# Head norms in two batches of eight, transposed decays and beta behind the inverse in the delta rule, and another first accumulator for the output projection

### What does this kernel compute?

```python
qb = l2norm(qb.reshape(B, T, B_HEADS, B_KDIM))
kb = l2norm(kb.reshape(B, T, B_HEADS, B_KDIM))
...
decay = jnp.exp(jnp.where(incl, gi[..., :, None] - gi[..., None, :], -jnp.inf))
kb = ki * bi[..., None]
a_low = jnp.where(strict, jnp.einsum('bhid,bhjd->bhij', kb, ki) * decay, 0.0)
rhs = jnp.concatenate([vi * bi[..., None], kb * jnp.exp(gi)[..., None]], axis=-1)
sol = lax.linalg.triangular_solve(eye + a_low, rhs, left_side=True, lower=True, unit_diagonal=True)
u, w = sol[..., :B_VDIM], sol[..., B_VDIM:]
v_new = u - jnp.einsum('bhck,bhkv->bhcv', w, S)
attn = jnp.einsum('bhik,bhjk->bhij', qi, ki) * decay
out = (jnp.einsum('bhck,bhkv->bhcv', qi * jnp.exp(gi)[..., None], S)
       + jnp.einsum('bhij,bhjv->bhiv', attn, v_new))
S = (S * jnp.exp(g_last)[..., None]
     + jnp.einsum('bhck,bhcv->bhkv', ki * jnp.exp(g_last - gi)[..., None], v_new))
...
merged = jax.nn.sigmoid(ga) * y_a + jax.nn.sigmoid(gb) * y_b
out = jnp.einsum('btd,de->bte', merged, w_o_l)
```

### What does the change do?

Norms: eight heads in a batch with buffers of 512 columns and six PSUM regions for the sums; the 8 sample columns of all 16 heads are normed together; the zB steps between are placed anew (12, then 4, 8, 8 and 32). Delta rule: decay and masks are built transposed, so the masked product of keys is `Mb[1]` directly and that of queries and keys is `atT` directly; the inverse begins from `Mb[1]`; beta is taken off `vb` and `nbe` and applied as the scale in the copy to `vnew`; the last squaring and the last addition are cut to the 64x64 block that is not zero. Output projection: it begins on `pj[1]`, and its first tile waits for the last merged tile only before its last step.

```diff
@@ -193,8 +193,8 @@
         vnew = vnf[:, 768:896]
-        nrm = [idf[:, 0:T], idf[:, T:2 * T], idf[:, 2 * T:3 * T], qm[:, 0:T]]
+        nrm_s = vnf[:, 896:1024]
         cvt = kIT[:, :]
@@ -301,7 +301,7 @@
-            return 8 * (n // 4) + n % 4 + 1
+            return 16 * (n // 8) + n % 8 + 1
@@ -500,10 +500,10 @@
                 g.affine_select(out=Ds, in_=Di, compare_op=ALU.is_gt, fill=0.0, base=0,
-                                pattern=[[0, TT], [-1, P]], channel_multiplier=1).then_inc(g_msk, 1)
+                                pattern=[[0, TT], [1, P]], channel_multiplier=-1).then_inc(g_msk, 1)
                 pool.wait_ge(g_msk, 2 * h + 1)
                 g.affine_select(out=Di, in_=Di, compare_op=ALU.is_ge, fill=0.0, base=0,
-                                pattern=[[0, TT], [-1, P]], channel_multiplier=1).then_inc(g_msk, 1)
+                                pattern=[[0, TT], [1, P]], channel_multiplier=-1).then_inc(g_msk, 1)
                 if h:
@@ -822,19 +822,26 @@
+            sums_ps = [pj[0][:, 0, :], pj[0][:, 1, :]] + [mb[r][:, :] for r in range(4)]
+            pe.wait_ge(cv_sb, 6)
             def head_sums(n):
                 pe.wait_ge(nq_sq, n + 1)
-                if n >= 1:
-                    pe.wait_ge(nq_rt, nq_ln(n - 1))
-                for half in range(2):
-                    m = te.matmul(pj[0][:, half, 0:HALF], ones[:, :], nrm[n % 4][:, half * HALF:half * HALF + HALF],
-                                  start=True, stop=True)
-                m.then_inc(nq_ps, 1)
+                if n >= 6:
+                    pe.wait_ge(nq_rt, nq_ln(n - 6))
+                te.matmul(sums_ps[n % 6], ones[:, :], nrm_g[n % 8], start=True, stop=True).then_inc(nq_ps, 1)
+            zb_part(12)
+            for n in range(8):
+                head_sums(n)
+                zb_part(n % 2)
             zb_part(8)
-            for n in range(16):
+            for n in range(8, 16):
                 head_sums(n)
-                zb_part(4 if n >= 4 else 2)
+                zb_part(1)
+            pe.wait_ge(s_sq, 1)
+            pe.wait_ge(nq_rt, nq_ln(10))
+            te.matmul(sums_ps[4][:, 0:P], ones[:, :], nrm_s, start=True, stop=True).then_inc(s_nps, 1)
+            zb_part(32)
             pe.wait_ge(nq_done, 16)
@@ -848,33 +855,33 @@
                               start=True, stop=True)
-                    m = te.matmul(pj[0][:, 0, c * P:c * P + P], UB[:, U_BQ + h, tok(c)], UB[:, U_BK + h, tok(c)],
+                    m = te.matmul(pj[0][:, 0, c * P:c * P + P], UB[:, U_BK + h, tok(c)], UB[:, U_BQ + h, tok(c)],
                                   start=True, stop=True)
...
                 for c in range(TT):
-                    m = te.transpose(mb[2][:, c * P:c * P + P], Mb[0][:, c, :], ident[:, :])
+                    m = te.transpose(mb[2][:, c * P:c * P + P], Mb[1][:, c, :], ident[:, :])
                 m.then_inc(g_tr, 1)
                 gate_part(1)
-                pe.wait_ge(g_at, h + 1)
-                for c in range(TT):
-                    m = te.transpose(pj[0][:, 1, c * P:c * P + P], outn[:, c, :], ident[:, :])
-                m.then_inc(g_tr, 1)
-                pe.wait_ge(g_nt, 2 * h + 1)
+                pe.wait_ge(g_nt, h + 1)
                 pe.wait_ge(g_y, 7 * h + 1)
...
                     for c in range(TT):
-                        m = te.matmul(mb[3][:, c * P:c * P + P], Mb[2 * (s % 2)][:, c, :], Yt[:, c, :], start=True, stop=True)
+                        if s < 6:
+                            m = te.matmul(mb[3][:, c * P:c * P + P], Mb[2 * (s % 2)][:, c, :], Yt[:, c, :], start=True, stop=True)
+                        else:
+                            m = te.matmul(mb[3][0:64, c * 64:c * 64 + 64], Mb[0][64:P, c, 0:64], Yt[64:P, c, 64:P], start=True, stop=True)
                     m.then_inc(g_yps, 1)
...
                         pe.wait_ge(g_mt, 5 * h + s - 1)
+                    n = P if s < 6 else 64
                     for c in range(TT):
-                        m = te.matmul(mb[0][:, c * P:c * P + P], MT[:, c, :], M[:, c, :], start=True, stop=True)
+                        m = te.matmul(mb[0][:, c * n:c * n + n], MT[:, c, :], M[:, c, 0:n], start=True, stop=True)
                     m.then_inc(g_sq, 1)
@@ -888,7 +895,7 @@
                 gate_part(1)
-                pe.wait_ge(g_nt, 2 * h + 2)
+                pe.wait_ge(g_at, h + 1)
                 pe.wait_ge(g_y, 7 * h + 7)
@@ -896,8 +903,9 @@
                     gate_part(1)
-                    pe.wait_ge(c_r, e + 1)
-                    te.matmul(mb[1][:, c * P:c * P + P], Yt[:, c, :], rr, start=True, stop=True).then_inc(c_vps, 1)
+                    if c:
+                        pe.wait_ge(c_r, 3 * h + c)
+                    te.matmul(mb[1][:, c * P:c * P + P], Yt[:, c, :], rr if c else vb[:, 0, :], start=True, stop=True).then_inc(c_vps, 1)
                     gate_part(1)
@@ -936,7 +944,7 @@
             zb_part(8)
-            pe.wait_ge(s_sq, 1)
+            pe.wait_ge(s_sq, 2)
             te.matmul(mb[0][:, 192:256], ones[:, :], gsm[:, 4, :], start=True, stop=True).then_inc(s_nps, 1)
@@ -974,8 +982,6 @@
-            pe.wait_ge(y_evac, 32)
             def out_T(i, j, first):
@@ -990,7 +996,14 @@
                         pe.wait_ge(proj_evac, 4 * i + (92 + u - 1))
-                    project(u % 2, u % 2, mT16)
+                    if first and u == 0:
+                        pe.wait_ge(y_evac, 31)
+                        for k in range(KT - 1):
+                            project_step(1, 0, mT16, k)
+                        pe.wait_ge(y_evac, 32)
+                        project_step(1, 0, mT16, KT - 1)
+                    else:
+                        project((u + 1) % 2, u % 2, mT16)
                     if not (first and u == 0):
@@ -1249,31 +1262,33 @@
-            def norms(n0, n1):
-                for b in range(n0, n1, 4):
-                    for n in range(b, b + 4):
-                        if n >= 4:
-                            act.wait_ge(nq_done, n - 3)
-                        sc.activation(nrm[n % 4], UB[:, U_BQ + n % 16, :], ACT.Square).then_inc(nq_sq, 1)
-                    if 0 < b < 16:
-                        zb_out(b // 4 - 1)
-                    for n in range(b, b + 4):
-                        act.wait_ge(nq_ps, n + 1)
-                        sc.activation(nrm[n % 4].rearrange("p (h n) -> p h n", h=2), pj[0][:, :, 0:HALF], ACT.Ln, bias=eps_c,
-                                      scale=1.0 if n < 16 else 1.0 / HD).then_inc(nq_rt, 1)
-                    act.wait_ge(nq_rt, nq_ln(b + 3))
-                    for n in range(b, b + 4):
-                        sc.activation(nrm[n % 4], nrm[n % 4], ACT.Exp, scale=-0.5).then_inc(nq_rt, 1)
-            norms(0, 16)
+            sums_ps = [pj[0][:, 0, :], pj[0][:, 1, :]] + [mb[r][:, :] for r in range(4)]
+            for b in (0, 8):
+                for n in range(b, b + 8):
+                    if b:
+                        act.wait_ge(nq_done, n - 7)
+                    sc.activation(nrm_g[n % 8], UB[:, U_BQ + n, 0:NP], ACT.Square).then_inc(nq_sq, 1)
+                if b:
+                    sc.activation(nrm_s.rearrange("p (h b) -> p h b", b=NS), UB[:, U_BQ:U_BQ + 16, NP:T], ACT.Square).then_inc(s_sq, 1)
+                for n in range(b, b + 8):
+                    act.wait_ge(nq_ps, n + 1)
+                    sc.activation(nrm_g[n % 8], sums_ps[n % 6], ACT.Ln, bias=eps_c).then_inc(nq_rt, 1)
+                if b:
+                    act.wait_ge(s_nps, 1)
+                    link(sc.activation(nrm_s, sums_ps[4][:, 0:P], ACT.Ln, bias=eps_c))
+                zb_out(b // 8)
+                act.wait_ge(nq_rt, nq_ln(b + 7))
+                for n in range(b, b + 8):
+                    sc.activation(nrm_g[n % 8], nrm_g[n % 8], ACT.Exp, scale=-0.5).then_inc(nq_rt, 1)
+                if b:
+                    sc.activation(nrm_s, nrm_s, ACT.Exp, scale=-0.5).then_inc(s_nrt, 1)
+            zb_out(2)
             zb_out(3)
...
                 act.wait_ge(g_nt_in, h + 1)
-                sc.activation(Di, Di, ACT.Exp, scale=-1.0).then_inc(g_exp, 1)
-                act.wait_ge(g_y, 7 * h + 1)
-                sc.activation(Mb[1], mb[2][:, :].rearrange("p (c n) -> p c n", c=4), ACT.Copy).then_inc(g_nt, 1)
-                act.wait_ge(g_tr, 2 * h + 2)
-                sc.activation(atT, pj[0][:, 1, :].rearrange("p (c n) -> p c n", c=4), ACT.Copy).then_inc(g_nt, 1)
+                sc.activation(Di, Di, ACT.Exp).then_inc(g_exp, 1)
+                act.wait_ge(g_tr, h + 1)
+                sc.activation(Mb[0], mb[2][:, :].rearrange("p (c n) -> p c n", c=4), ACT.Copy).then_inc(g_nt, 1)
                 for s in range(1, 6):
@@ -1281,7 +1296,8 @@
                     act.wait_ge(c_vps, TT * h + c + 1)
-                    sc.activation(vnew, mb[1][:, c * P:c * P + P], ACT.Copy).then_inc(c_vn, 1)
+                    e = c * BH + h
```

(59 more changed lines are left out.)

### What did one profiled run look like?

One profiled execution on the slowest core, in us unless ns is written; L12 is line 12 of the kernel. 1 busy time (PEld: TensorE's weight loads), 2 busy tenths in 40 slices (PEclk: granted clock), 3 DMA queues, 4 the chain that ended last, 5 costly groups with the idle time before them and its releaser, 6 DMA issues.

```text
span 1936.2 us, 37123 instructions
## 1 busy us (share of the span) xinstructions
PE 1823.8 (94%) x15470; PEld 1542.4 (80%) x15470; DVE 890.1 (46%) x1682; ACT 594.3 (31%) x968; POOL 240.5 (12%) x306
## 2 busy tenths in 40 slices
PE   5999989999999999789988899999999999999996
PEld 4888875888888888677676788888887888878885
DVE  5312136214568787765311444454443455552223
ACT  4212235222132333234435422222225322222332
POOL 4573003700000000020230000000000000000000
PEclk9999999998999999899988899999999999999998
DMA  7254341422433333321332122222222255553343
GB/s 239 79 154 113 102 111 30 125 83 72 109 88 101 95 93 102 87 73 42 91 97 53 44 68 68 68 68 68 70 71 65 85 142 160 158 152 99 99 130 131
DMA packets 291160, 187.89 MB, mean 97 GB/s; under 512 B 12399, under 2 KB 276848, under 8 KB 289202
## 3 DMA queue, kind: packets, MB, share of 16 engines
q1 hardware_dynamic: 267190, 154.77, 29.0%
q0 software_dynamic: 7168, 16.80, 2.9%
q10 hardware_dynamic: 16692, 14.75, 2.3%
HBM read 167.44 MB, written 19.03 MB: 96 GB/s over the span
## 4 chain that ended last, share of the span: by engine, by line
PE 84%; DVE 8%; ACT 4%; issue 2%; DMA 1%; ACTq 0%; DVEq 0%; POOL 0%; SPq 0%
PE pj L578 65%; PE mb L877 2%; PE mb L870 2%; PE pj L676 1%; DVE idx L1499 1%; PE pj L557 1%; PE mb L886 1%; DVE wsp L1395 1%; ACT wsp L1044 1%; PE mb L951 1%; PE pj L765 1%; PE mb L935 1%; PE mb L747 1%; PE mb L666 1%; PE pj L830 1%
## 5 line engine op out<-in xcount | busy, mean ns | idle before, releaser
L578 PE MATMUL pj<-hT,wsp 128*128 128x260 f16 x8640 | 1057.4, 278 | 11.6 <-ACT UA L1069 3.6
L578 PEld LDWEIGHTS pj<-hT,wsp 128*128 128x128 f16 x8640 | 851.8, 99 | 166.5 <-issue 28.3
L1395 DVE SCALAR_TENSOR_TENSOR wsp<-raw,wsp 128x2048 f16<-128x2048 f32 x121 | 276.8, 2288 | 219.2 <-ACT wsp L1044 216.0
L1044 ACT ACTIVATE wsp<-raw 128x2048 f16<-128x2048 f32 x121 | 230.4, 1904 | 138.4 <-PE pj L578 129.1
L578 PE MATMUL pj<-UB,wsp 128*128 128x260 f16 x2304 | 264.1, 274 | 3.4 <-DVE UB L1930 3.4
L578 PEld LDWEIGHTS pj<-UB,wsp 128*128 128x128 f16 x2304 | 222.5, 97 | 50.4 <-issue 12.1
L457 POOL DMA_INDIRECT UB<-in_cache_kidx_dram,off_i x128 | 145.4, 1136 | 231.1 <-PE mb L666 154.1
L578 PE MATMUL pj<-UA,wsp 128*128 128x260 f16 x768 | 88.4, 273 | 0.7 <-issue 0.7
L578 PEld LDWEIGHTS pj<-UA,wsp 128*128 128x128 f16 x768 | 74.3, 97 | 12.4 <-issue 1.0
L1819 DVE COPY UA<-mb 128x512 f32<-128x512 f32 x48 | 33.2, 692 | 92.4 <-PE mb L877 92.4
L1069 ACT ACTIVATE UA<-pj 128x520 f32 (+1 forms) x28 | 16.8, 601 | 190.1 <-PE pj L578 182.7
(11 more groups left out here) (429 smaller groups left out, 1851.7 us busy)
## 6 DMA issues: line engine op xcount, KB each, us to landing
raw<-in_w_in_dram SPq DMA_DIRECT2D x92, 1024.0 KB
raw<-in_w_o_dram SPq DMA_DIRECT2D x16, 1024.0 KB
raw<-in_w_pa_dram SPq DMA_DIRECT2D x16, 512.0 KB
raw<-in_w_pb_dram SPq DMA_DIRECT2D x16, 512.0 KB
gates<-kIT ACTq DMA_DIRECT2D x16, 260.0 KB, 2.0
idx<-gates SPq DMA_DIRECT2D x16, 260.0 KB, 2.9
UA<-in_x_prompt_dram SPq DMA_DIRECT2D x4, 1024.0 KB, 12.8
UB<-in_state_ssm_dram POOLq DMA_DIRECT2D x16, 256.0 KB, 5.8
```

The source lines that it names most:

```text
L578: m = te.matmul(pj[pair][:, half, 0:HALF], wsp[:, slot, ws, k0 + k, :], rhs[:, k, xs, half * HALF:half * HALF + HALF], start=(k == 0 and w ...
L1044: sc.activation(wsp[:, slot, 0, :, :].rearrange("p k n -> p (k n)"), raw[:, slot, :, :].rearrange("p k n -> p (k n)"), ACT.Copy, scale=W_S ...
L1395: ve.scalar_tensor_tensor(out=wsp[:, slot, 1, :, :].rearrange("p k n -> p (k n)"), in0=raw[:, slot, :, :].rearrange("p k n -> p (k n)"), s ...
```

### What were the times without the change?

| | before |
|---|---|
| time, median of 3 runs | 1935.37 us |
| time of the profiled execution | 1937.95 us |
| span of the profiled execution | 1936.2 us |
| granted TensorE clock, mean | 0.968 |
| TensorE matmul busy (PE) | 1823.8 us, 94% |
| TensorE weight load busy (PEld) | 1542.4 us, 80% |
| VectorE busy (DVE) | 890.1 us, 46% |
| ScalarE busy (ACT) | 594.3 us, 31% |
| GpSimd busy (POOL) | 240.5 us, 12% |
| share of PE in the chain that ended last | 84% |
| start of the stage of the norms (first zB step before the head sums) | 1008.89 us |
| start of the delta rule (first L843) | 1088.92 us |
| start of the output projection | 1735.17 us |

### What was expected?

TensorE was taken to bound nearly the whole kernel. Norms with head 0 at -14 us, delta rule -14 us and output projection -5 us gave 1935 - 33 = 1902 us, range 1893 to 1911.

### Did it help?

| | before | after |
|---|---|---|
| time | 1936.49 us, median of 4 (1931.25 to 1940.1) | 1906.87 us, median of 4 (1900.56 to 1908.4) |
| span of the profiled execution | 1936.2 us | 1906.0 us |
| its own time | 1937.95 us | 1908.4 us |
| granted clock, mean | 0.968 | 0.972 |
| PE busy | 1823.8 us | 1808.4 us |

A forecast was written before the change was run, and what follows sets the result against it.

The forecast's parts named there:

- 65 us: Forecast length of the norms stage before the delta rule, which took 80.0 us before the change.
- about 2 us of slow clock: Norms: behind the one batch boundary left with two batches, the clock was to cost about 2 us more.
- two batches leave one such boundary: Norms: of three batch boundaries with TensorE waits and slow matmuls, part of a 23 us excess, one would remain.
- Head 0 of the delta rule: Start of delta rule: waits about 3 us for weight split and decay, may lose 1.5 us clock, avoids 2.7 us slow clock.
- 1.8 us per head: Delta rule: claimed saving for each head, times eight heads -14 us.
- The dropped transposes and their wait: Delta rule, per head: four transposes go, 0.45 us, and with them the 0.3 us wait before the first square.
- the last inverse step: Delta rule, per head: it moves 64 columns instead of 128, saving about 0.4 us.
- the smaller last addition: Delta rule, per head: the last addition is smaller, which frees some 0.3 us of waits.
- The sixth squaring: Delta rule, per head: it moves 64 columns instead of 128, saving about 0.35 us.
- beta behind the inverse: Delta rule: applying beta behind the inverse was to cost the chain nothing.
- The output projection: Its start: the 3.35 us wait for the last merge and 1.5 us lost to slow clock behind it go, -5 us.
- The norms with head 0: Norms stage at 65 us together with head 0's waits and clock at the delta rule's start: -14 us.

### Why was the prediction right, and where its sizes were off?

**The main cause is that TensorE's waits in the norms are now covered.** The stage of the query and key norms went from 80.0 to 62.7 us in the profiles, the largest part of the gain; with the norms changed alone the kernel was 10.5 us faster, with the delta rule alone 9.6 us and with the output projection alone 5.7 us. Before, TensorE stood idle three times for 3 to 4.5 us while ScalarE and VectorE finished a batch and began the next, and 2.6 us at the end; behind each of the three it ran at half clock, where 24 projection matmuls took 5.36 us instead of 2.85 us. After, there is one such wait, of 2.28 us, three of about 1 us for an evacuation, and no slow clock. So the waits fell from 13.3 to 5.0 us, and 7.5 us of slow clock in the projection matmuls went with them. The forecast said 65 us. One step of it, about 2 us of slow clock behind the boundary that is left, did not happen: the granted clock there was 1.00.

**The forecast tied this to the number of batches ("two batches leave one such boundary"), and fewer batches turned out not to be needed.** With four batches of four, in the new buffers, and 12, 12 and 9 slices behind the last sum of a batch, the stage took 61.3 us and the kernel was 34.8 us faster than before (ratio 0.9804, 0.9776 to 0.9832). Eight heads in a batch only make it easier to have enough slices in one place. What counts is how many slices stand over one passage of ScalarE and VectorE: from the last logarithm of a batch to the first square of the next it took 6.5 us with four heads in a batch and 8.5 us with eight, and a slice is 0.67 us. How much of this the added buffers make possible, beside the slices, no run separates. The counter-proof was four batches in the old buffers with slices moved from the last boundary to the end: the end was covered, a new wait of 2.35 us opened where they were missing, and the stage became 0.6 us longer; the kernel's 2.1 us (0.2 to 5.4) do not come from it.

**Head 0 of the delta rule was to wait 3 us, to lose 1.5 us of clock and to be spared 2.7 us of slow clock.** It waited 1.51 us and lost none. VectorE's product that ended this wait had itself waited for the first mask on GpSimd, which took 0.64 us here, where the mean of the eight heads in the kernel before is 2.0 us. The slow clock before had cost 1.7 us and not 2.7 us: the matmuls that open head 0 took 5.29 us before and 3.55 us after. The stretch came out 0.1 us shorter than before where these three terms have it 1.8 us longer.

**The delta rule was forecast at 1.8 us per head and gave 1.3 us, 10.3 us in all**, and 9.6 us when it was changed alone. The dropped transposes and their wait gave 0.73 us for 0.75 forecast, the last inverse step 0.38 us for 0.4, the smaller last addition 0.36 us for 0.3. Two terms failed. The sixth squaring was to save 0.35 us by moving 64 columns instead of 128, and saved 0.05 us: it still loaded 128 weight columns. Loading only the 64 that it needs brought its slot from 0.95 to 0.61 us; the loads of 64 columns took 0.138 us and those of 128 took 0.192 us. The Trainium skill's page "TensorE: Matmul & The Clock Gate", section "LDWEIGHTS (loading the stationary operand)", has the load's time go by its columns, in proportion. The trace agrees in the direction only: half the columns took 0.72 of the time. The other term is beta behind the inverse, which was to cost the chain nothing: the copy to `vnew`, which now carries beta as a scale per partition, took 0.367 us instead of 0.278 us and stands in the serial scan, 0.06 us in each of four chunks. With the scale, and so beta, left out it took 0.277 us, and the 0.06 us went too. The page "ScalarE: Activation LUTs", section "What ACT_TABLE_LOAD costs", in the Trainium skill gives about 93 ns for each operand that is read per partition. The 0.089 us measured agree.

**The output projection was forecast at 5 us and gave 4.8 us in the trace**, 5.7 us (ratio 0.9968) when it was changed alone: the wait of 3.35 us and the slow clock behind it went together.

**Not in the forecast at all: 3.3 us lost in the samples stage, whose code is the same.** There TensorE is busy almost without a gap and yet falls to half clock: for 5 us and parts of the stretches beside them before, for 10 us and more after. The stage took 71.1 us with the delta rule changed alone, 74.4 us with the norms changed alone, and 67.9 us with all of it and four batches. So nothing points to the denser delta rule. Whether the norms are is open: the three kernels whose norms run in two batches took 74.4, 74.4 and 87.4 us in this stage, the five others 67.8 to 71.2 us, with one profile of each. With the norms alone changed the kernel was 10.5 us faster, against 17.3 us in that stage of its trace; beside those 3.3 us, what became of the missing 6.8 us is left open.

**That the sum came so close is in part luck.** The norms with head 0 were put down at 14 us (the terms themselves add to 13.2) and gave 17.4 us in the trace, the delta rule was put down at 14 us and gave 10.3 us, and the samples stage took back 3.3 us that were not in the sum.

### What carries over to other kernels?

Where fillers hide another engine's work, count for each passage the busy time of the other engines and the time of the fillers above it; lay fillers by the largest uncovered passage before changing the batch size, and look at what the moved ones had covered. Here the waits that went paid again through the clock behind them, so price a wait together with the slow stretch in the rows that follow. Before cutting a float32 matmul's moving side, look whether its weight load sets the pace, and cut both.

### What did the runs show of the hardware?

The clock fell with TensorE fully busy. In the samples stage float32 matmuls with only two moving columns alternate with projection slices; windows of that stage follow, first of the kernel with the norms in four covered batches, then of the one with beta left out and the sixth squaring's weights cut. The very last window begins with such matmuls and goes on with projection slices alone:

```profile
1459.00:1464.00 5.00, 5.00 (x43) 4.50 (x42) 4.96 (x6) 4.97 (x10) 0.00 (x0) 0.86 0.00 0
1464.00:1469.00 5.00, 5.00 (x50) 4.70 (x48) 4.93 (x8) 2.70 (x5) 0.00 (x0) 1.00 0.76 208
```

```profile
1455.00:1460.00 5.00, 5.00 (x26) 4.13 (x26) 5.00 (x7) 4.97 (x9) 0.00 (x0) 0.50 0.00 0
1490.00:1495.00 5.00, 5.00 (x25) 4.09 (x26) 2.71 (x7) 2.62 (x3) 0.00 (x0) 0.50 0.01 3
```

PE is busy 5.00 of 5 us in each, as the profile counts it, at 1.2 GHz in the second pair; a group of the two-column matmuls took 1.71 us there and 0.95 us at full clock. The stage took 67.8, 67.9, 71.1, 71.1, 71.2, 74.4, 74.4 and 87.4 us in the eight profiles, each of another kernel: a spread larger than some of the effects studied here, and a reason to read an effect from its own stage. A wait of 2.28 us in the norms left the clock at 1.0, while waits of 3.5 and 1.0 us, one after the other, and also of 2.15 and 0.95 us, were followed by half clock in the kernel before: the length of the longest wait alone does not tell.
